# Splitting the last tile of a residual projection and interleaving three tiles of the next projection behind an RMS norm

### Which function is being tuned?

```python
y_lat = concat([oa * silu(ag), ob * silu(bg)]) @ w_out      # 512 latent tokens, width 1024
y_ctx = concat([oa_c * silu(c_ag), ob_c * silu(c_bg)]) @ w_out   # 256 context tokens
x_lat = x_lat + g_l * y_lat
x_ctx = x_ctx + g_c * y_ctx
# odd layer
h_lat = rms_norm_2(x_lat, norm_g[1]) * (1.0 + sc_l) + sh_l
h_ctx = rms_norm_2(x_ctx, norm_g[1]) * (1.0 + sc_c) + sh_c
cv, cgl, cg, dq, dk, dv, dg = split_cols(h_lat @ w_in, ODD_WIDTHS)
u = cv * sigmoid(cgl)     # "u0" makes two of the four tiles of cv and of cgl, "u1" the others
```

### What does the change do?

- The last tile of wo2 is written out: latent tokens first, with a signal of their own; then the column product of the modulation table; then the context tokens. VectorE adds the latent part on the first signal, and ScalarE squares it then. The modulation sums that were set behind the last tile are set ahead of its residual.
- The square of the last tile isn't added to the running sum. TensorE sums the columns of the running sum (seven tiles) and of the last square into the same accumulators.
- TensorE waits for the weights and banks of the first three tiles of u0, then runs ten matmuls whose result isn't used (`pe_idle`), the spread, and six more of them. The first three tiles of u0 are computed together over the features 0 to 4, and one by one over 5 to 7; the fourth tile follows alone.
- The rounding of weight chunks beside u0 is moved by one tile (chunk u0+3 right behind the root; u0+4 to u0+6 behind tiles 0 to 2).

```diff
--- before.py
+++ after.py
@@ -392,8 +392,8 @@
                 round_after[job, u + n - 1] = n_chunks + c + 3
             else:
                 chunk_last.append((job, u + n - 1))
-                if not (job == "qA" and c >= 3 or job == "up" and (c < 3 or c == 43)):
-                    round_after[job, u] = n_chunks + c + 3 + (job in ("qA", "up"))
+                if not (job == "qA" and c >= 3 or job == "up" and (c < 3 or c == 43) or job == "u0" and c == 3):
+                    round_after[job, u] = n_chunks + c + 3 + (job in ("qA", "up", "u0"))
             u += n
         n_tiles[job] = u
         n_chunks += len(ends)
@@ -439,9 +439,10 @@
     cols_set = signal("cols_set", range(n_groups))
     cond_turned = signal("cond_turned", [0])
 
+    last_x = signal("last_x", ["product", "added"])
     squared = signal("squared", [e for n in ("h2", "hx0", "c0", "layer", "c1", "final") for e in each(n, DT)])
     summed = signal("summed", [(n, t) for n in ("mix", "down", "c0", "layer", "c1", "final")
-                               for t in range(n in ("c0", "c1"), DT)])
+                               for t in range(n in ("c0", "c1"), DT - (n == "layer"))])
     h2_summed = signal("h2_summed", range(1, DT))
     cleared = signal("cleared", ["mix", "down", "layer", "final"])
     sqsum = signal("sqsum", [(n, t) for n in NORMS[2:] for t in (range(DT) if n == "hx0" else (DT - 1,))])
@@ -789,9 +790,9 @@
         ins.then_inc(*tile_done.by(job, u))
         yield
 
-    def pe_gemm(job, xs, ready=None, after_tile=None, first=0, order=None):
-
-        for u in range(first, len(SOURCES[job])):
+    def pe_gemm(job, xs, ready=None, after_tile=None, first=0, order=None, tiles=None):
+
+        for u in range(first, tiles or len(SOURCES[job])):
             c = first_chunk[job] + u
             PE.wait_ge(*chunk_lo(c))
             hi, lo = chunk_views(c)
@@ -2558,7 +2559,7 @@
 
     def act_residual(job, name):
         def evict(u):
-            ACTE.wait_ge(*freed_dve(job, u))
+            ACTE.wait_ge(*(last_x("added") if (job, u) == ("wo2", DT - 1) else freed_dve(job, u)))
             if u == 0:
                 ACTE.wait_ge(*cleared(name))
             if u >= 2:
@@ -2572,15 +2573,21 @@
     def dve_residual(job, name, layer, ctx):
         def evict(u):
             b = ring_bank(job, u)
-            DVE.wait_ge(*tile_done(job, u))
+            halves = (job, u) == ("wo2", DT - 1)
+            DVE.wait_ge(*(last_x("product") if halves else tile_done(job, u)))
             new = bank(b), xT[:, u, :]
             if job == "wo3":
                 new = strips(new[0]), grid(new[1])
             ins = DVE.scalar_tensor_tensor(new[1], new[0], modT[:, layer, 16 + u, 0:1], new[1], ALU.mult, ALU.add)
+            if halves:
+                ins.then_inc(*last_x.by("added"))
+                DVE.wait_ge(*tile_done(job, u))
             if ctx:
                 ins = DVE.scalar_tensor_tensor(cT[:, u, :], bank(4 + b, CTX), modT[:, layer, 16 + u, 1:2], cT[:, u, :],
                                                ALU.mult, ALU.add)
             ins.then_inc(*freed_dve.by(job, u))
+            if halves:
+                return
             DVE.wait_ge(*squared(name, u))
             dve_add_square(name, u)
             if name == "final" and u:
@@ -2610,7 +2617,18 @@
         pe_gated("bg", XC)
         PE.wait_ge(*g_prod("bg", 2))
         run(pe_gemm("wo2", [(Tail(ghi, CTX), Tail(glo, CTX), SEQ), (Tail(ghi, 0), Tail(glo, 0), CTX)],
-                    ready=lambda n, k: PE.wait_ge(*g_lo(("ag", "bg")[k // 4], k % 4)), after_tile=late_product))
+                    ready=lambda n, k: PE.wait_ge(*g_lo(("ag", "bg")[k // 4], k % 4)), after_tile=late_product, tiles=DT - 1))
+        c, b = first_chunk["wo2"] + DT - 1, ring_bank("wo2", DT - 1)
+        PE.wait_ge(*chunk_lo(c))
+        hi, lo = chunk_views(c)
+        wait_bank("wo2", DT - 1)
+        for k in range(DT):
+            ins = mm3(bank(b), hi[:, k], lo[:, k], ghi[:, k, CTX:], glo[:, k, CTX:], k == 0, k == DT - 1)
+        ins.then_inc(*last_x.by("product"))
+        late_product(DT - 1)
+        for k in range(DT):
+            ins = mm3(bank(b + 4, CTX), hi[:, k], lo[:, k], ghi[:, k, 0:CTX], glo[:, k, 0:CTX], k == 0, k == DT - 1)
+        ins.then_inc(*tile_done.by("wo2", DT - 1))
 
     def act_even_out():
         ACTE.wait_ge(*p_attended("E", 23))
@@ -2630,17 +2648,50 @@
                     if m:
                         dve_mod_set(1, MOD_LATE + m - 1)
                     dve_weigh(1, MOD_LATE + m)
+            if u == DT - 1:
+                dve_mod_set(1, MOD_CHUNKS - 1)
             next(done)
-        dve_mod_set(1, MOD_CHUNKS - 1)
-
-
+
+
+
+
+    U0_FIRST = 3
 
     def pe_odd_projections():
         PE.wait_ge(*mod_set(1, MOD_CHUNKS - 2))
-        pe_sum_of_sum("hx1", acc["layer"], summed("layer", DT - 1))
+        PE.wait_ge(*summed("layer", DT - 2))
+        for b in range(NB):
+            PE.matmul(bank(7, 1, b), acc["layer"][:, b * P:(b + 1) * P], ones[:, 0:1], start=b == 0, stop=False,
+                      skip_group_check=True)
+        PE.wait_ge(*squared("layer", DT - 1))
+        for b in range(NB):
+            ins = PE.matmul(bank(7, 1, b), asq["layer"][(DT - 1) % 2][:, b * P:(b + 1) * P], ones[:, 0:1], start=False,
+                            stop=True, skip_group_check=True)
+        ins.then_inc(*sqsum.by("hx1", DT - 1))
+        views = [chunk_views(first_chunk["u0"] + u) for u in range(U0_FIRST)]
+        for u in range(U0_FIRST):
+            PE.wait_ge(*chunk_lo(first_chunk["u0"] + u))
+            wait_bank("u0", u)
+        pe_idle(10, views[0][0].rearrange("p k n -> p (k n)"), 0)
         pe_spread("hx1", 5)
         PE.wait_ge(*mod_set(1, MOD_CHUNKS - 1))
-        run(pe_gemm("u0", X, ready=lambda n, k: PE.wait_ge(*n_lo("hx1", k))))
+        pe_idle(6, views[0][0].rearrange("p k n -> p (k n)"), 0)
+
+        def u0_step(u, k):
+            hi, lo = views[u]
+            ins = mm3(bank(ring_bank("u0", u)), hi[:, k], lo[:, k], hhi[:, k, :], hlo[:, k, :], k == 0, k == DT - 1)
+            if k == DT - 1:
+                ins.then_inc(*tile_done.by("u0", u))
+
+        for k in range(5):
+            PE.wait_ge(*n_lo("hx1", k))
+            for u in range(U0_FIRST):
+                u0_step(u, k)
+        for u in range(U0_FIRST):
+            for k in range(5, DT):
+                PE.wait_ge(*n_lo("hx1", k))
+                u0_step(u, k)
+        run(pe_gemm("u0", X, first=U0_FIRST))
         pe_sum_of_sum("c1", wdiag["c1"], summed("c1", DT - 1))
         u1 = pe_gemm("u1", X)
         next(u1)
@@ -2695,6 +2746,7 @@
         ACTE.wait_ge(*product(1, MOD_CHUNKS - 1))
         ACTE.dma_start(nmask[:], a["t_near_mask"]).then_inc(near_landed, 16)
         act_rms("hx1", False)
+        act_round(first_chunk["u0"] + 3)
         act_apply("hx1", hhi, shift(1, 0))
         act_squares_summed("c1", cT)
         run(act_glu(0))
```

### Where does the old version spend its time?

One profiled execution on the slowest core, in us unless ns is written; L12 is line 12 of the kernel. 1 busy time (PEld: TensorE's weight loads), 2 busy tenths in 40 slices (PEclk: granted clock), 3 DMA queues, 4 the chain that ended last, 5 costly groups with the idle time before them and its releaser, 6 DMA issues.

```text
span 1831.6 us, 24668 instructions
## 1 busy us (share of the span) xinstructions
PE 1730.7 (94%) x9426; PEld 1382.0 (75%) x9426; DVE 1036.3 (57%) x2054; ACT 738.0 (40%) x1456; POOL 615.1 (34%) x264
## 2 busy tenths in 40 slices
PE   6999999889999999999999899999889989999997
PEld 5889666778888778888887676655568876896676
DVE  2798545542233565455887515566653666984563
ACT  5222354552233444344222442366653225225553
POOL 3777232252344454544443022100002322631142
PEclk9999999999999999999999799999999999999998
DMA  8556221132224233332753021100001432320031
GB/s 231 157 165 173 75 70 47 47 104 80 81 81 138 69 92 98 99 96 87 218 158 110 12 77 46 35 1 1 1 1 58 127 118 62 106 70 30 30 91 47
DMA packets 254882, 155.23 MB, mean 85 GB/s; under 512 B 6001, under 2 KB 250926, under 8 KB 254766
## 3 DMA queue, kind: packets, MB, share of 16 engines
q1 hardware_dynamic: 251518, 147.12, 27.4%
q10 hardware_dynamic: 3248, 6.55, 1.1%
HBM read 151.55 MB, written 2.10 MB: 84 GB/s over the span
## 4 chain that ended last, share of the span: by engine, by line
PE 86%; DVE 6%; issue 4%; ACT 3%; POOL 0%; DMA 0%; SPq 0%; DVEq 0%; ACTq 0%
PE ps L765 68%; PE ps L2272 3%; PE ps L2283 2%; PE ps L2302 2%; PE ps L1532 1%; PE ps L1516 1%; PE ps L1480 1%; DVE probs L2374 1%; PE ps L982 1%; DVE h_lo L1073 1%; PE ps L1524 1%; PE ps L1038 1%; DVE scaled_hx L1080 1%; PE ps L2308 1%; PE ps L2037 0%
## 5 line engine op out<-in xcount | busy, mean ns | idle before, releaser
L746 POOL TENSOR_TENSOR w_lo<-w_raw,w_hi 128x1024 fp32r<-128x1024 f32 (+1 forms) x220 | 565.1, 2573 | 1143.3 <-ACT w_hi L694 1142.9
L765 PE MATMUL ps<-h_hi,w_lo 128*128 128x512 f32 x1088 | 437.5, 402 | 15.1 <-DVE h_lo L1073 9.4
L765 PE MATMUL ps<-h_hi,w_hi 128*128 128x512 f32 x1088 | 426.6, 392 | 0.0
L765 PE MATMUL ps<-h_lo,w_hi 128*128 128x512 f32 x1088 | 426.2, 392 | 0.0
L765 PEld LDWEIGHTS ps<-h_hi,w_lo 128*128 128x128 f32 x1088 | 205.9, 189 | 72.9 <-issue 15.5
L694 ACT ACTIVATE w_hi<-w_raw 128x1024 fp32r<-128x1024 f32 (+1 forms) x220 | 228.6, 1044 | 39.4 <-PE ps L765 24.2
L765 PEld LDWEIGHTS ps<-h_hi,w_hi 128*128 128x128 f32 x1088 | 205.6, 189 | 44.2
L765 PEld LDWEIGHTS ps<-h_lo,w_hi 128*128 128x128 f32 x1088 | 206.2, 190 | 41.4 <-issue 1.7
L1465 DVE SCALAR_TENSOR_TENSOR mod_sums_odd<-mod_raw,small,mod_sums_odd 128x256 f32<-128x256 f32 x168 | 104.2, 691 | 0.0
L2357 ACT ACTIVATE probs<-probs,small 128x512 f32<-128x512 f32 (+3 forms) x128 | 93.7, 733 | 24.3 <-DVE small L2374 21.5
L2283 PE MATMUL ps<-ident,probs 128*128 128x128 f32 x528 | 85.6, 287 | 15.1 <-ACT probsT L2340 7.0
(11 more groups left out here) (414 smaller groups left out, 3310.9 us busy)
## 6 DMA issues: line engine op xcount, KB each, us to landing
w_raw<-in_w_in SPq DMA_DIRECT2D x56, 512.0 KB, 5.5
mod_raw<-in_mod_w SPq DMA_DIRECT2D x24, 1024.0 KB, 5.2
w_raw<-in_w_up SPq DMA_DIRECT2D x44, 512.0 KB, 3.8
w_raw<-in_od_w_in SPq DMA_DIRECT2D x28, 512.0 KB, 3.8
w_raw<-in_ev_w_in SPq DMA_DIRECT2D x20, 512.0 KB, 3.8
w_raw<-in_w_down SPq DMA_DIRECT2D x16, 512.0 KB, 3.8
w_raw<-in_w_mem_kv SPq DMA_DIRECT2D x8, 512.0 KB, 3.7
w_raw<-in_w_attn_branch SPq DMA_DIRECT2D x8, 512.0 KB, 3.8
```

Source lines behind the costliest of these rows:

```text
L746: POOL.tensor_tensor(wlo[:, p, 0:n], raw[:, p, 0:n], f(whi[:, p, 0:n]), ALU.subtract).then_inc(*chunk_lo.by(c))
L765: ins = PE.matmul(out, l, r, start=first and n == 0, stop=last and n == 2)
```

### How long did it take before?

| | before |
|---|---|
| time, median of 3 (lowest to highest) | 1832.56 us (1830.98 to 1833.15) |
| profiled execution: its time, its span | 1832.94 us, 1831.6 us |
| mean granted TensorE clock | 0.98 of full |
| TensorE busy | 1730.7 us (94%) |
| VectorE busy | 1036.3 us (57%) |
| ScalarE busy | 738.0 us (40%) |
| GpSimd busy | 615.1 us (34%) |
| chain that ended last, by engine | PE 86%, DVE 6%, issue 4%, ACT 3% |

### What happened to the run time?

The edit hardly moved the run time (-0.4%).

| | before | after |
|---|---|---|
| time, median of 13 (lowest to highest) | 1832.56 us (1830.98 to 1836.53) | 1825.56 us (1822.75 to 1831.03) |
| ratio to before, 95% interval | | 0.996 (0.995 to 0.9971) |
| profiled execution: its time, its span | 1832.94 us, 1831.6 us | 1831.0 us, 1829.6 us |

The account below looks back on a forecast made before the run. TensorE was to become the limit of the first odd job: -6.6 us there, +1.1 for a later first feature, sum -5.5 us if the clock falls, about -8 if not; forecast 1826.3 us, range 1823.8 to 1829.2.

Parts of the forecast that it names:

- the clock falls in the filling: Clock at the 1.2 GHz level near 1504.3, during the ten filling matmuls: 5.5 us gained, against about 8 us without the fall.
- The job's length: First odd job (u0), three tiles fed per feature: TensorE becomes the limit, 96 x 0.231 = 22.2 us against 28.8, -6.6 us.
- The squares off the chain: Between even output projection and first odd job: latent residual starts earlier, squares ready when TensorE is; 1.5 us off the chain.
- the third tile's low weights: Before the filling: TensorE waits for these, ready at 1506.4 before the change, forecast 1.7 us earlier, near 1504.7.
- The filling's price: Ten filling matmuls ahead of the spread: 4.3 us at 1.2 GHz, first low feature 1.1 us later; at full clock 1511.1.
- The filling's worth: Sixteen filling matmuls around the spread: no separate gain forecast; the 96 matmuls behind were reckoned at 0.231 us each.
- Nothing behind is fixed in time: After the first odd job: nothing looks absolute in time, so the gain should reach the kernel's end.

### Why was the prediction right, and which step was off?

The main cause of the gain is that three tiles of the first odd job share each feature as it comes. With that alone the kernel was 6.2 us faster than before (ratio 0.9966, interval 0.9955 to 0.9978); with everything but that it was 2.7 us faster (0.9985, 0.9975 to 0.9994). The whole change took 1825.56 us against 1832.56, 7.0 us less; forecast were 1826.3 us and a range of 1823.8 to 1829.2. The forecast wasn't the result of one sum, but a value between two: 5.5 us less if the clock falls in the filling, about 8 us less if it doesn't. The clock did fall, and the stage from the last wide matmul of the even output projection to the end of the first odd job became 6.6 us shorter. That the median lies only 0.7 us from the forecast is in part luck, as the gain itself is known to some 2 us (5.3 to 9.2 by the interval).

- **The job's length, forecast at 22.2 us instead of 28.8: right.** VectorE makes a low feature every 1.68 us in the kernel before, 1.71 us in the changed one. With one tile, each feature gives TensorE three matmuls, 0.69 us of work at 2.4 GHz, and 75 matmuls are left when the eighth feature comes. With three tiles each gives nine, 2.1 us, so TensorE sets the pace. In the profile after, the 96 matmuls of the job are one piece of 22.20 us at 0.231 us each. VectorE is ahead all along, but at the last feature only just: the three tiles are taken one by one from the sixth feature on, and the eighth was ready at 1525.48, 0.09 us before the first matmul that waits for it. With the interleaving taken out again and the rest of the change kept, the end of the old order is back: the eighth feature, and 17.30 us of 75 matmuls behind it.
- **The squares off the chain, forecast at 1.5 us: right in size.** The column sums ended 5.6 us after the last wide matmul, against 7.1 us before. The split last tile with its directly summed square, without the interleaving and the filling, made the kernel 2.0 us faster (0.9989, 0.9979 to 0.9998); in that trace 1.2 us more came from the rest of the chain, mostly a spread that ran while the clock was still high. In the changed kernel itself the spread doesn't wait for the column sums any more: its operand is ready at 1506.85, and it begins behind the filling at 1509.78. What the filling waits for, the third tile's low weights, came 6.0 us after the last wide matmul, against 8.1 before: 2.1 us sooner, where 1.7 were forecast.
- **The filling's price, forecast as a first feature 1.1 us later than before: wrong in size.** It came 14.2 us after the last wide matmul, against 14.3 us. The prediction let the clock stay at 1.2 GHz to the end of the ten filling matmuls (4.3 us) and into the spread. It rose to 2.4 GHz within the filling: those ten took 3.89 us, 0.4 less, and the spread 0.87 us in the chain, 0.7 less than the 1.6 us that had been reckoned. So the stage gained 6.6 us and not 5.5.
- **The filling's worth.** The prediction gave none of the gain to it, beyond the clock for the 96 matmuls. Without the sixteen filling matmuls the kernel was 6.2 us faster than before (0.9966, 0.9952 to 0.9979), no clear difference from the whole change (0.996, 0.995 to 0.9971). The two traces show why: without filling the spread begins 2.8 us earlier after the last wide matmul, but takes 2.06 us instead of 0.87 and the 96 matmuls take 23.78 us instead of 22.20. What the clock wins, the wait for the third tile's weights and the ten matmuls ahead of the spread lose. That it is worth nothing at all isn't shown: the two intervals together leave anything from some 2 us lost to some 4 us won by it (an estimate).
- **Nothing behind is fixed in time: right, but the profiled execution doesn't show it plainly.** Its span is only 2.0 us shorter than before. It was 1.3 us late before the stage begins and gave back 1.6 us twice behind it, where the granted clock was 0.91 instead of 0.96 and 1.00. Between the job's end and the first of these places the lead stayed at 5.35 us. The median of 13 executions has the gain of 7.0 us.

What stays open: the single contributions are known no better than the times allow, and each stage is read from one execution, whose clock may have fallen and risen elsewhere than in another. The moved rounding of the weights was never run alone. In the traces the stage is 4.3 us shorter with the interleaving alone, 2.7 with the split last tile and its directly summed square alone, 6.6 with both (with or without filling); the whole times give 6.2, 2.0 and 6.2 or 7.3 us by their ratios, each uncertain by one to two microseconds.

### What carries over to other kernels?

When a producer hands its features to a matmul job one by one, compare its time for one feature (1.68 us here) with the matmul work that a feature releases (0.69 us with one tile, 2.1 us with three). Open as many output tiles together as make the second the larger, if their weights and accumulators are there; here this moved more time than shortening the chain ahead of it. Be wary of matmuls that only keep the clock up and stand ahead of something on the chain: here they lost there, in the traces, what the clock gave back. And compare stages from a common mark, since a profiled execution can be 5 us off the median.

### What did the runs show of the hardware?

The same instructions met the low clock at other places in two traces. The ten filling matmuls took 3.89 us in the trace of the whole change (granted clock 0.56 from 1505.0 to 1508.6) and 2.53 us in that of the kernel without interleaving, with the same instructions on TensorE ahead of them. Over 13 executions of the changed kernel the mean clock went from 0.979 to 0.984 and the time from 1831.0 to 1822.75 us, 8.3 us, more than the whole gain.

The Trainium skill, "TensorE: Matmul & The Clock Gate", section "Part 1: The HAM clock gate", says that the same kernel can see different numbers of matmuls at the low rate, since the gate's phase isn't tied to the kernel's start. The traces agree, for two kernels that differ only behind the place: 3.89 against 2.53 us for the same ten matmuls.
